# A chunked recurrence in a hybrid decoder step: two chunks of 64 per token tile, each with its own state update, in place of one block of 128

### Which function is being tuned?

```python
def hgrn2_chunked(q, logf, k, v, s0):          # chunks of C = 64 tokens, head width 128
    ...
    def step(S, inp):
        qi, gi, ki, vi = inp
        b = jnp.cumsum(gi, axis=2)
        bl = b[:, :, -1:, :]
        qe = qi * jnp.exp(b)
        ke = ki * jnp.exp(-b)
        inter = jnp.einsum('bhck,bhkv->bhcv', qe, S)
        A = jnp.where(mask, jnp.einsum('bhck,bhsk->bhcs', qe, ke), 0.0)
        intra = jnp.einsum('bhcs,bhsv->bhcv', A, vi)
        S_new = jnp.exp(bl[:, :, 0, :])[..., None] * S + jnp.einsum(
            'bhsk,bhsv->bhkv', ki * jnp.exp(bl - b), vi)
        return S_new, inter + intra
```

### Which lines change?

The block of a recurrence step becomes the chunk of 64. The re-basing in the middle of a tile goes (a small copy and a subtraction on VectorE, a small exponential on ScalarE), and the mask becomes block diagonal with two blocks of 64. Each tile now has two state updates: the transposed keys go to two zero-padded tiles, each holding the rows of one chunk, and TensorE multiplies both with the values. The output of a tile takes two products of 64 columns, each with the state ahead of its chunk, where before there was one of 128 columns (and none in the first tile). The state is kept in four tiles, starts from zeros and is copied out at the end; the scaled updates are applied with one VectorE operation for each chunk. The output of a tile now waits for the first update of the same tile.

```diff
--- before.py
+++ after.py
@@ -1634,9 +1634,8 @@
 
 
 def exp_decay(act, k, s, j):
-    act.wait_ge(s.cum, j * 3 + 3)
+    act.wait_ge(s.cum, j * 1 + 1)
     act.activation(s.ke[:, 0:SEQ], s.b[:, :], ACT.Exp, scale=-1.0).then_inc(s.exp_minus, 1)
-    act.activation(s.el[:, 8:16], s.el[:, 8:16], ACT.Exp)
     act.activation(s.b[:, :], s.b[:, :], ACT.Exp).then_inc(s.exp_plus, 1)
 
 
@@ -1655,12 +1654,6 @@
     dve.tensor_copy(s.el[:, 16:24], s.f[:, SEQ:T]).then_inc(s.el_ready, 1)
     dve.wait_ge(s.logf, j * 1 + 1)
     dve.tensor_tensor_scan(s.b[:, :], k.reset[:, :], s.b[:, :], 0.0, ALU.mult, ALU.add).then_inc(s.cum, 1)
-    dve.wait_ge(s.cum, j * 3 + 1)
-    dve.tensor_copy(s.el[:, 8:16], s.b[:, CHUNK - 1:SEQ:P]).then_inc(s.cum, 1)
-    dve.wait_ge(s.cum, j * 3 + 2)
-    first = s.b[:, :].rearrange("p (a c) -> p a c", c=P)[:, :, 0:CHUNK]
-    dve.tensor_tensor(first, first, s.el[:, 8:16].unsqueeze(2).to_broadcast((P, TILES, CHUNK)), ALU.subtract)\
-        .then_inc(s.cum, 1)
 
 
 def keys(dve, k, s, j):
@@ -1674,7 +1667,7 @@
 
 def queries(dve, k, s, j, first=False):
     dve.wait_ge(s.exp_plus, j * 1 + 1)
-    dve.tensor_copy(s.el[:, 0:8], s.b[:, P - 1:SEQ:P]).then_inc(s.el_ready, 1)
+    dve.tensor_copy(s.el[:, 0:16], s.b[:, CHUNK - 1:SEQ:CHUNK]).then_inc(s.el_ready, 1)
     if first:
         dve.wait_ge(s.first_used, 6)
     else:
@@ -1714,20 +1707,21 @@
     def updates(n):
 
         pe.wait_ge(s.kt_used, h * 8 + (n + 1))
-        if n >= 2:
-            pe.wait_ge(s.u_used, h * 8 + (n - 1))
-        at = slice((n % 2) * P, (n % 2 + 1) * P)
-        pe.matmul(k.bank[6][:, at], s.kt[n % 2][:, :], s.v[:, n, :], start=True, stop=True).then_inc(s.u_ready, 1)
+        wait(pe, s.u_used, h * 16 + 2 * n)
+        for c in range(2):
+            pe.matmul(k.bank[6][:, c * P:(c + 1) * P], s.kt[n % 2][:, c, :], s.v[:, n, :], start=True, stop=True)\
+                .then_inc(s.u_ready, 1)
 
     def output(n):
+        pe.wait_ge(s.state, h * 17 + (2 * n + 2))
         pe.wait_ge(s.sc_used, h * 8 + (n + 1))
         wait(pe, s.o_used, h * 9 + n)
         o = k.bank[7]
-        if n:
-            pe.wait_ge(s.state, h * 13 + (2 * n - 1))
-            pe.matmul(o[:, 0:P], s.s[n % 2][:, :], s.qe[:, n * P:(n + 1) * P], start=True, stop=False,
-                      skip_group_check=True)
-        last = pe.matmul(o[:, 0:P], s.v[:, n, :], s.sc[n % 2][:, :], start=n == 0, stop=True, skip_group_check=True)
+        for c in range(2):
+            cols = slice(n * P + c * CHUNK, n * P + (c + 1) * CHUNK)
+            pe.matmul(o[:, c * CHUNK:(c + 1) * CHUNK], s.s[(2 * n + c) % 4][:, :], s.qe[:, cols],
+                      start=c == 0, stop=False, skip_group_check=True)
+        last = pe.matmul(o[:, 0:P], s.v[:, n, :], s.sc[n % 2][:, :], start=False, stop=True, skip_group_check=True)
         if n == 7:
             pe.wait_ge(s.ss_new, h * 8 + 8)
             for b in range(DEC):
@@ -1781,16 +1775,18 @@
     if 1 <= n < 9:
 
         m = n - 1
-        act.wait_ge(s.u_ready, h * 8 + (m + 1))
-        if m >= 2:
-            act.wait_ge(s.state, h * 13 + (2 * m - 4 if m > 2 else 1))
-        act.activation(s.ue[m % 2][:, :], k.bank[6][:, (m % 2) * P:(m % 2 + 1) * P], ACT.Identity,
-                       scale=s.el[:, m:m + 1]).then_inc(s.u_used, 1)
+        act.wait_ge(s.u_ready, h * 16 + (2 * m + 2))
+        for c in range(2):
+            if m >= 2:
+                act.wait_ge(s.state, h * 17 + (2 * m - 1))
+            act.activation(s.ue[m % 2][:, c, :], k.bank[6][:, c * P:(c + 1) * P], ACT.Identity,
+                           scale=s.el[:, 2 * m + c:2 * m + c + 1]).then_inc(s.u_used, 1)
     if n < 8:
         act.wait_ge(s.kt_ready, h * 8 + (n + 1))
         if n >= 2:
-            act.wait_ge(s.u_ready, h * 8 + (n - 1))
-        last = act.activation(s.kt[n % 2][:, :], k.bank[4][:, 0:P], ACT.Copy)
+            act.wait_ge(s.u_ready, h * 16 + 2 * (n - 1))
+        act.activation(s.kt[n % 2][0:CHUNK, 0, :], k.bank[4][0:CHUNK, 0:P], ACT.Copy)
+        last = act.activation(s.kt[n % 2][CHUNK:P, 1, :], k.bank[4][CHUNK:P, 0:P], ACT.Copy)
         if n == 1:
             last = act.activation(s.keys_f[0:DEC, :], k.bank[4][0:DEC, P:2 * P], ACT.Copy)
         last.then_inc(s.kt_used, 1)
@@ -1812,6 +1808,8 @@
 
 
 def core_vector(dve, k, s, h, n):
+    if n == 0:
+        dve.memset(s.s[0][:, :], 0.0).then_inc(s.state, 1)
     if 2 <= n < 10:
         m = n - 2
         dve.wait_ge(s.o_ready, h * 9 + (9 if m == 7 else m + 1))
@@ -1820,21 +1818,11 @@
         if m == 7:
             dve.tensor_copy(s.qe[:, SEQ:T], k.bank[7][:, P:P + DEC]).then_inc(s.o_used, 1)
     if 1 <= n < 9:
-        m = n - 1
-        dve.wait_ge(s.u_used, h * 8 + n)
-        added = s.ue[m % 2][:, :]
-        if m:
-            whole = s.s_out if m == 7 else s.s[2]
-            dve.wait_ge(s.state, h * 13 + (2 * m - 1))
-            if m == 7:
-                wait(dve, s.pstate_stored, h * 16)
-            dve.scalar_tensor_tensor(whole[:, :], s.s[m % 2][:, :], s.el[:, m:m + 1], added, ALU.mult, ALU.add)\
-                .then_inc(s.pstate_ready if m == 7 else s.state, 1)
-            added = whole[:, :]
-        if m < 7:
-            if m:
-                dve.wait_ge(s.state, h * 13 + 2 * m)
-            dve.tensor_scalar(s.s[n % 2][:, :], added, s.el[:, 8 + n:9 + n], None, ALU.mult).then_inc(s.state, 1)
+        for c in (2 * (n - 1), 2 * (n - 1) + 1):
+            dve.wait_ge(s.u_used, h * 16 + (c + 1))
+            dve.wait_ge(s.state, h * 17 + (c + 1))
+            dve.scalar_tensor_tensor(s.s[(c + 1) % 4][:, :], s.s[c % 4][:, :], s.el[:, c:c + 1],
+                                     s.ue[(n - 1) % 2][:, c % 2, :], ALU.mult, ALU.add).then_inc(s.state, 1)
     if n < 8:
         wait_apart(dve, s.sc_ready, h * 8 + (n + 1), s.dve_passed)
 
@@ -1860,6 +1848,10 @@
             dve.scalar_tensor_tensor(s.ss[:, b, :], s.ss[:, b, :], s.el[:, 16 + b:17 + b],
                                      k.bank[5][:, (1 + b % 2) * P:(2 + b % 2) * P],
                                      ALU.mult, ALU.add).then_inc(s.ss_new, 1)
+    if n == 10:
+        wait(dve, s.pstate_stored, h * 16)
+        dve.wait_ge(s.state, h * 17 + 17)
+        dve.tensor_copy(s.s_out[:, :], s.s[0][:, :]).then_inc(s.pstate_ready, 1)
 
 
 def finish_square(act, k, s, h):
@@ -2111,7 +2103,7 @@
         pair_high(act, k, s, j, 0, 6, first)
         core_turned(act, k, s, h)
         if first:
-            act.wait_ge(s.zeroed, 5)
+            act.wait_ge(s.zeroed, 7)
         for hf in range(1, 14):
             n = hf - 1
             if hf in (1, 5, 7):
@@ -2235,9 +2227,11 @@
         h = j - 1
         if first:
             dve.wait_ge(s.prod, PLAIN)
+            for n in range(2):
+                dve.memset(s.kt[n][:, :, :], 0.0).then_inc(s.zeroed, 1)
             for tile in (s.kst, s.vst):
                 dve.memset(tile[:, :].bitcast(F32), 0.0).then_inc(s.zeroed, 1)
-            dve.wait_ge(s.zeroed, 5)
+            dve.wait_ge(s.zeroed, 7)
         else:
             pair_low(dve, k, s, j, 0, 6)
         to = ((s.q[:, half(0)], s.f[:, half(1)], s.f[:, half(0)]) if kind == HGRN else
@@ -2313,7 +2307,7 @@
         ahead(j + 1, 0, (0, 1), edge)
         if kind == LAST_HGRN:
             finish_vector(dve, k, s, j - 1)
-            dve.wait_ge(s.zeroed, 6)
+            dve.wait_ge(s.zeroed, 8)
         else:
             lru_tail(dve, k, s, j)
         if edge:
@@ -2944,16 +2938,16 @@
     ninth = r.at
     k.mid.sc = [r.put(f"sc{n}", [P, P], F32) for n in range(2)]
     k.mid.el = r.put("el", [P, 24], F32)
-    k.mid.ue = [r.put(f"ue{n}", [P, P], F32) for n in range(2)]
+    k.mid.ue = [r.put(f"ue{n}", [P, 2, P], F32) for n in range(2)]
     r = Region(w1, ring.at)
     k.mid.v = r.put("v", [P, TILES + 1, P], F32)
     k.mid.ss = r.put("ss", [P, DEC, P], F32)
     k.mid.keys_f = r.put("keys_f", [P, P], F32)
     k.mid.vst = r.put("vst", [P, P], F32R)
     k.mid.kst = r.put("kst", [P, P], F32R)
-    k.mid.s = [r.put(f"s{n}", [P, P], F32) for n in range(3)]
+    k.mid.s = [r.put(f"s{n}", [P, P], F32) for n in range(4)]
     k.mid.s_out = r.put("s_out", [P, P], F32)
-    k.mid.kt = [r.put(f"kt{n}", [P, P], F32) for n in range(2)]
+    k.mid.kt = [r.put(f"kt{n}", [P, 2, P], F32) for n in range(2)]
 
     k.mid.sgt = Region(gates_at, end).put("sgt", [P, 2, T], F32)
     k.mid.xr = Region(xr, gates_at).put("xr", [P, T + 3], F32)
@@ -3174,7 +3168,8 @@
     vectors = [a["ffn1_norm"][0], a["mix_norm"][0], a["ffn2_norm"][0], a["final_norm"], a["hgrn_out_norm"][0],
                a["conv_b"][0], *a["conv_w"][0], a["lru_b_a"][0], a["lru_b_x"][0], a["lru_lambda"][0],
                a["hgrn_lower_bounds"][0], a["hgrn_lower_bounds"][1]]
-    causal = np.arange(P)[:, None] <= np.arange(P)[None, :]
+    chunk_of = np.arange(P) // CHUNK
+    causal = (chunk_of[:, None] == chunk_of[None, :]) & (np.arange(P)[:, None] <= np.arange(P)[None, :])
     row = np.arange(P)
```

### What did one profiled run look like?

The page is one execution under the profiler, slowest core; times in us unless marked ns, Lnnn a source line. Parts: engine busy times, 40 slices in busy tenths (PEclk is TensorE's granted clock), DMA queues, the critical chain, the costliest instruction groups (busy, mean ns, idle before and its releaser), DMA issues.

```text
span 2513.2 us, 51536 instructions
## 1 busy us (share of the span) xinstructions
PE 2462.3 (98%) x19305; PEld 2421.6 (96%) x19305; DVE 1702.6 (68%) x2879; ACT 1306.1 (52%) x2203; POOL 179.4 (7%) x210
## 2 busy tenths in 40 slices
PE   8999999999998999999999999999999999999997
PEld 7999999999988999999999999999999999999997
DVE  6766667777677777677576766443486677767676
ACT  5355455555466666665656655311444555555554
POOL 0011111111130000000000000000200111111110
PEclk9999999999999999999999999999999999999999
DMA  3345555555631222211321225423113555555555
GB/s 123 111 102 125 126 125 118 122 121 118 180 118 37 76 68 76 68 60 63 117 85 67 101 76 202 146 101 118 32 45 122 123 117 120 123 123 125 125 126 183
DMA packets 78566, 271.06 MB, mean 108 GB/s; under 512 B 8320, under 2 KB 12800, under 8 KB 77952
## 3 DMA queue, kind: packets, MB, share of 16 engines
q1 hardware_dynamic: 55424, 185.11, 21.3%
q0 software_dynamic: 23040, 84.55, 17.7%
HBM read 154.86 MB, written 114.77 MB: 107 GB/s over the span
## 4 chain that ended last, share of the span: by engine, by line
PE 83%; DVE 7%; ACT 3%; DMA 3%; issue 3%; POOL 0%; DVEq 0%; SPq 0%; ACTq 0%; POOLq 0%
PE banks L146 26%; PE banks L147 26%; PE banks L148 26%; DMA raw<-w_slabs 1%; PE banks L1939 1%; DMA x_sum<-f_snap 1%; DMA x_sum<-f_part 1%; DVE b L1657 1%; DVE mix_blk_lo L499 1%; ACT mix_u_hi L1374 1%; PE banks L1734 1%; DVE mix_u_lo L1379 0%; DVE mix_blk_f L475 0%; PE banks L435 0%; DVE mix_sum L1400 0%
## 5 line engine op out<-in xcount | busy, mean ns | idle before, releaser
L146 PE MATMUL banks<-f_blk_hi,f_u_hi 128*128 128x258 f32 x2496 | 708.1, 284 | 5.8 <-DVE f_blk_lo L499 5.0
L147 PE MATMUL banks<-f_blk_lo,f_u_hi 128*128 128x258 f32 x2496 | 706.4, 283 | 0.0
L148 PE MATMUL banks<-f_blk_hi,f_u_lo 128*128 128x258 f32 x2496 | 705.5, 283 | 0.0
L146 PE MATMUL banks<-mix_blk_hi,mix_u_hi 128*128 128x258 f32 x1808 | 526.2, 291 | 5.6 <-DVE vb L1414 2.3
L147 PE MATMUL banks<-mix_blk_lo,mix_u_hi 128*128 128x258 f32 x1808 | 511.5, 283 | 0.0
L148 PE MATMUL banks<-mix_blk_hi,mix_u_lo 128*128 128x258 f32 x1808 | 510.3, 282 | 0.0
L146 PEld LDWEIGHTS banks<-f_blk_hi,f_u_hi 128*128 128x128 f32 x2496 | 472.1, 189 | 8.9 <-DVE f_blk_lo L499 4.0
L148 PEld LDWEIGHTS banks<-f_blk_hi,f_u_lo 128*128 128x128 f32 x2496 | 471.9, 189 | 0.0
L147 PEld LDWEIGHTS banks<-f_blk_lo,f_u_hi 128*128 128x128 f32 x2496 | 471.7, 189 | 0.1
L146 PEld LDWEIGHTS banks<-mix_blk_hi,mix_u_hi 128*128 128x128 f32 x1808 | 342.5, 189 | 12.5 <-issue 7.2
L147 PEld LDWEIGHTS banks<-mix_blk_lo,mix_u_hi 128*128 128x128 f32 x1808 | 342.4, 189 | 3.0
(11 more groups left out here) (282 smaller groups left out, 4370.2 us busy)
## 6 DMA issues: line engine op xcount, KB each, us to landing
raw<-w_slabs SPq DMA_DIRECT2D x220, 512.0 KB, 3.4
x_sum<-f_part POOLq DMA_DIRECT2D x126, 516.0 KB, 7.8
x_sum<-f_snap POOLq DMA_DIRECT2D x18, 516.0 KB, 10.2
x_sum<-x POOLq DMA_DIRECT2D x16, 516.0 KB, 5.7
x<-x_sum SPq DMA_DIRECT2D x16, 516.0 KB, 8.6
sg_kept<-sgt SPq DMA_DIRECT2D x8, 1032.0 KB, 5.7
sgs<-sg_kept SPq DMA_DIRECT2D x16, 516.0 KB, 4.5
x<-x_t SPq DMA_DIRECT2D x8, 516.0 KB, 8.3
```

Of the source, the lines that this page charges most:

```text
L146: pe.matmul(out, wh, xh, start=start, stop=False, skip_group_check=chained)
L147: pe.matmul(out, wh, xl, start=False, stop=False, skip_group_check=chained)
L148: return pe.matmul(out, wl, xh, start=False, stop=stop, skip_group_check=chained)
```

### How long did it take before?

| what | value |
|---|---|
| time, median of 3 runs | 2512.17 us (2511.75 to 2514.98) |
| profiled execution | 2514.98 us, span in the trace 2513.2 us |
| TensorE (PE) busy | 2462.3 us, 98% of the span |
| weight loads of TensorE (PEld) busy | 2421.6 us, 96% |
| VectorE (DVE) busy | 1702.6 us, 68% |
| ScalarE (ACT) busy | 1306.1 us, 52% |
| GpSimd (POOL) busy | 179.4 us, 7% |
| chain of work that ended last | PE 83%, DVE 7%, ACT 3%, DMA 3%, issue 3% |

### Did it help?

New time over old: 1.0078, so slower.

The changed kernel takes 2532.8 us (median; 2532.11 to 2533.46), 20.7 us more than the kernel before in four runs (2512.07 us). The ratio of the times over all runs of both kernels is 1.0078, with a 95% interval of 1.0066 to 1.009; that is 19.6 us, 16.6 to 22.6. The forecast was 2536 us, 2526 to 2548.

The account below looks back on a forecast made before the run. The prediction took TensorE, busy 98% of the span, as the bound where the change acts. From 2512.2 us it added 30.6 for matmuls, took off 8 for waits and added 1.5 for the dependence: 2536 us, 2526 to 2548 in 8 of 10 cases.

Parts of the forecast that it names:

- Added TensorE work is paid almost in full: Stretch of the eight heads: TensorE's longest waits on VectorE total only 11.7 us, so 17 added matmuls per head cost 30.6 us.
- A matmul of 64 columns costs as much as one of 128: State products on TensorE: column count hardly matters, so a 64-column product should also cost 0.225 us.
- half price for half the columns: State products: 64 columns cost half and all 11.7 us of waits are absorbed, giving 2516.5 us; same time had chance 0.05.
- 8 us of waits come back: TensorE's waits on VectorE in the heads: most of 7.8 us for vm and some of 2.3 us for vb vanish.
- 1.5 us for places where the new dependence doesn't fit: Output's product after its own tile's update: some slack exists, with 1.5 us added for places where it doesn't fit.

### Why was the prediction right?

The cause of the slowdown is TensorE's added work: 17 more float32 matmuls per head at 0.225 us each, 30.6 us in eight heads, on an engine that is busy 98% of the time. With nothing but these matmuls added to the kernel before, it took 24.9 us more (2538.82 against 2513.92 us); the whole change took 20.7 us more, because it also removes the re-basing, which alone made the kernel 7.4 us faster (2506.52 us). The rest of the change, ScalarE's and VectorE's additional work and the new dependence, adds little: over seven heads the two parts alone give 21.2 - 6.4 = 14.8 us, and the whole change 15.9.

- **Added TensorE work is paid almost in full: right as the main term, too strong as a rule.** The forecast counted 30.6 us of matmuls and took 6.5 us net off. Added alone, the matmuls cost 24.9 us, and in the whole change 20.7: two thirds were paid, and the rest was waits that went.
- **A matmul of 64 columns costs as much as one of 128: right.** In the trace after the change, four records of 64-column products take 0.45 us, and two records of a 128-column product 0.22 us. The changed kernel with one 128-column state product per tile in place of the two of 64 was about 10.8 us faster; at half price for half the columns it would not have gained. The stationary operand has 128 columns each time, and the weight loads follow each other by 0.110 to 0.113 us in this trace whether 1, 64 or 128 columns stream. The Trainium skill, "TensorE: Matmul & The Clock Gate", section "LDWEIGHTS (loading the stationary operand)", has a load take its number of columns over 1.2 ns, about 107 ns for 128 columns; the measured step agrees within 6%, though the record of a load itself lasts 0.19 us. That the load sets the price is thus likely; no run here changed the stationary operand's columns, so it is not shown.
- **8 us of waits come back: too small.** By the gaps between weight loads 13.5 us came back in the profiled executions; by the medians it is 30.6 - 20.7 = 9.9 us, net of what the new dependence cost; in seven heads at full clock it is 26.8 - 15.9 = 10.9 us. The forecast expected most of the wait for vm to vanish (the sample tokens' values that VectorE prepares; 7.8 us fell to 1.5), which held; with the added matmuls alone it fell to 1.1. For vb and sg, two projection results that VectorE mixes out of banks that TensorE fills next, it counted only some of the 2.3 us for vb and nothing for sg. In the trace of the kernel before, the subtraction of the re-basing stands on VectorE directly ahead of the mix of vb that TensorE waits for. Removing the re-basing alone took both waits away and gave 7.4 us. Two errors are in this step: these waits went nearly altogether, not in part (0.9 of 6.3 us were left in the whole change, none without the re-basing), and their size was read from the matmul rows, 3.8 us in seven heads, where the weight loads show 6.3 us and the seven heads became 6.4 us shorter without the re-basing.
- **1.5 us for places where the new dependence doesn't fit: too large.** The output now waits for an update of its own tile, and TensorE waited for that 0.3 us, once. The slack that the timeline showed before, about 0.6 us, was enough.
- **The sum.** Both sizes missed toward the slow side, so they did not cancel: 6.5 us net were taken off and 9.9 came off by the medians, which is the 3 us between 2536 and 2532.8. The direction and the main term held.

The Trainium skill, "Perfetto Trace Analysis", section "Identifying the Most-Contended Engine", does not take matmul busy time as a measure of how close TensorE is to its limit, because pipelined matmuls look smaller in the trace, and uses the weight loads' busy share (beside the share of peak FLOPs). For waits these traces point the same way: over the seven heads the gaps between weight loads close the sum to 0.1 us for the change (26.8 - 11.0 = 15.8 against 15.9), while those between matmuls (10.1 us before, 0.5 after) leave 17.2.

### What carries over to other kernels?

On an engine that is busy 98% of the time, count instructions before anything else: splitting one small matmul into two halves doubled its cost here (0.222 to 0.225 us each, with 1, 64 or 128 columns), and the VectorE work that the split saved gave back only 7.4 of 30.6 us. Then sort the waits by what ends them. More TensorE work filled the wait for vm (7.8 to 1.1 us), but not that for vb, which TensorE's own product starts and VectorE's mix ends (2.3 to 2.6 us); that one went only when the VectorE work ahead of the mix went. Why the added work leaves it was not traced. And size TensorE's waits by the gaps between weight loads.

### What did the runs show of the hardware?

The same wait reads 0.26 us between matmuls and 0.43 us between weight loads: the record of a matmul of 258 columns lasts about 0.28 us while the next one starts about 0.12 us later, so some 0.16 us of each wait hides under the record before it. For short waits that is a large part: 3.8 us against 6.3 us in seven heads, and with the re-basing that caused them taken away these heads became 6.4 us shorter.
